# Scaling a norm's chunks in place of two buffers in an eight-core transformer layer

**Trace summary.** How to read it: one execution, slowest core, us unless ns; L and a number is a source line. 1 busy time by engine, 2 the same in 40 slices (tenths; PEclk the granted TensorE clock), 3 DMA queues, 4 the chain that set the end, 5 groups by cost and what they waited for, 6 DMA issues and landing times.

```text
span 1678.4 us, 25279 instructions; the slowest of 8 cores (1673.0 to 1678.4 us)
## 1 busy us (share of the span) xinstructions
PE 1517.8 (90%) x8548; PEld 693.4 (41%) x8548; DVE 948.3 (57%) x1646; ACT 493.0 (29%) x739; POOL 159.1 (9%) x235
## 2 busy tenths in 40 slices
PE   1679999999999996688888998999999999999998
PEld 1234444444444442233444444444334444444443
DVE  2256566555675565455546564455466666666666
ACT  2551111101111016665746566044421011111110
POOL 2231000000000013300000000021200000000000
PEclk9889999999999998799999899999999999999999
DMA  9905432344323422347325265574222222222005
GB/s 176 246 10 92 76 55 41 56 76 76 53 41 58 76 70 109 88 88 170 66 58 136 86 139 128 121 170 76 51 38 38 38 38 38 38 39 38 13 1 201
DMA packets 35786, 134.68 MB, mean 80 GB/s; under 512 B 5072, under 2 KB 5200, under 8 KB 33616
## 3 DMA queue, kind: packets, MB, share of 16 engines
q0 software_dynamic: 22560, 79.88, 29.3%
q1 hardware_dynamic: 13104, 53.18, 9.4%
HBM read 191.95 MB, written 20.97 MB: 127 GB/s over the span
## 4 chain that ended last, share of the span: by engine, by line
PE 79%; DVE 6%; DMA 5%; issue 4%; ACT 4%; POOL 1%; DVEq 0%; ACTq 0%; POOLq 0%; SPq 0%
PE ps L815 48%; PE ps L864 18%; PE ps L1053 3%; DMA arena<-wts 3%; PE ps L1042 3%; DVE arena L1271 3%; PE ps L896 2%; PE ps L842 1%; ACT arena L1097 1%; PE ps L988 1%; PE ps L1011 1%; DMA arena<-xin 1%; DVE arena L1215 1%; POOL arena L1503 1%; DMA arena<-ebias 1%
## 5 line engine op out<-in xcount | busy, mean ns | idle before, releaser
L815 PE MATMUL ps<-arena 128*128 128x512 bf16 (+1 forms) x4096 | 919.2, 378 | 24.5 <-DMA arena<-wts 6.9
L815 PEld LDWEIGHTS ps<-arena 128*128 128x128 bf16 x4096 | 403.7, 100 | 485.8 <-issue 71.5
L1271 DVE SCALAR_TENSOR_TENSOR arena<-ps,arena 128x512 f32<-128x512 f32 (+1 forms) x792 | 512.6, 713 | 6.5 <-PE ps L864 6.1
L864 PE MATMUL ps<-arena 128*128 128x512 bf16 (+1 forms) x1584 | 381.2, 370 | 42.0 <-DVE arena L1271 23.7
L1108 ACT ACTIVATE arena<-ps 128x512 f32<-128x512 f32 (+1 forms) x198 | 113.5, 574 | 861.4 <-PE ps L815 861.3
L1263 DVE TENSOR_TENSOR arena<-arena,ps 128x512 bf16<-128x512 f32 (+1 forms) x198 | 130.3, 658 | 413.8 <-PE ps L815 386.9
L864 PEld LDWEIGHTS ps<-arena 128*128 128x128 bf16 x1584 | 144.0, 98 | 250.1 <-issue 114.6
L1488 POOL DMA_DIRECT2D arena<-wts x150 | 80.3, 540 | 1234.6 <-PE ps L815 1003.4
L1097 ACT ACTIVATE arena<-arena 128x512 bf16<-128x512 f32 (+1 forms) x108 | 80.4, 776 | 43.2 <-DVE arena L1215 23.3
L1215 DVE TENSOR_TENSOR arena<-arena 128x512 f32<-128x512 f32 (+1 forms) x92 | 60.9, 683 | 52.3 <-ACT arena L1088 36.1
L1173 ACT ACTIVATE arena<-ps 128x1024 bf16<-128x1024 f32 (+2 forms) x96 | 76.6, 829 | 20.6 <-PE ps L988 20.4
(11 more groups left out here) (85 smaller groups left out, 655.6 us busy)
## 6 DMA issues: line engine op xcount, KB each, us to landing
arena<-wts POOLq DMA_DIRECT2D x150, 512.0 KB, 8.1
arena<-xin SPq DMA_DIRECT2D x8, 1024.0 KB, 13.4
xspill<-arena SPq DMA_DIRECT2D x4, 2048.0 KB, 6.7
arena<-xspill SPq DMA_DIRECT2D x4, 2048.0 KB, 15.3
yoT<-arena SPq DMA_DIRECT2D x32, 256.0 KB, 2.1
arena<-ebias SPq DMA_DIRECT2D x12, 640.0 KB, 4.7
arena<-ebias SPq DMA_DIRECT2D x8, 768.0 KB, 4.9
nkT<-arena SPq DMA_DIRECT2D x8, 256.0 KB, 2.5
```

Of the source, the lines that this page charges most:

```text
L815: mm = e.matmul(bank_ap(b)[:, 0:n], lhsT=w[:, kc, cs], rhs=xnview(kc, t), start=kc == 0, stop=kc == 7)
L864: mm = e.matmul(bank_ap(bk)[:, 0:n], lhsT=w[:, jj, m * 128:(m + 1) * 128], rhs=HB[:, HB_TURN[which, b, t] % 2, jj, 0:n], start=jj == 0, st ...
L1271: e.scalar_tensor_tensor(out=xview(m, t), in0=bank_ap(BANK["dn", which, b, t, m])[:, 0:n], scalar=DER[:, 6 * which + 2, m, cond:cond + 1], ...
```

**Old kernel.**

| | before |
|---|---|
| time, median of 3 runs | 1683.85 us (1682.64 to 1684.1) |
| the profiled execution | 1680.3 us, span of its slowest core 1678.4 us |
| TensorE busy | 1517.8 us (90%) |
| VectorE busy | 948.3 us (57%) |
| ScalarE busy | 493.0 us (29%) |
| GpSimd busy | 159.1 us (9%) |
| chain that ended last | PE 79%, DVE 6%, DMA 5%, issue 4%, ACT 4%, POOL 1% |

**Reference program.**

```python
def rms_norm(x, g):
    xf = x.astype(jnp.float32)
    y = xf * lax.rsqrt(jnp.mean(xf * xf, axis=-1, keepdims=True) + EPS)
    return (y * g.astype(jnp.float32)).astype(x.dtype)

def modulate(h, shift, scale):
    return h * (1.0 + scale) + shift

def trunk_layer(x, mod, lp, k_ctx=None, v_ctx=None):
    sh1, sc1, g1, sh2, sc2, g2, sh3, sc3, g3 = mod
    h = modulate(rms_norm(x, lp['g_ff1']), sh1, sc1)
    x = x + 0.5 * g1 * swiglu(h, lp['w_ff1_in'], lp['w_ff1_out'])
    h = modulate(rms_norm(x, lp['g_mix']), sh2, sc2)
    proj = h @ lp['w_in']
...
    x = x + g2 * (merged @ lp['w_out'])
    h = modulate(rms_norm(x, lp['g_ff2']), sh3, sc3)
    x = x + 0.5 * g3 * swiglu(h, lp['w_ff2_in'], lp['w_ff2_out'])
    return x, k, v
```

**Patch.** NORMS 5 to 9 get `bufs=0`: a scaling writes its product over the chunk of x that it reads, and the modulation reads it there. For tiles 0 to 3 a scaling waits for the tile's copy to HBM in place of an earlier modulation; tile 4 has no copy, and its scaling waits for rstd alone. The first two scalings of norm 10, which keeps two buffers, lose their wait on norm 9's modulations.

```diff
-NORMS += [Norm(5 + t, 1, t, "pa", "vvvp", "a") for t in range(5)]
+NORMS += [Norm(5 + t, 1, t, "pa", "vvvp", "a", bufs=0) for t in range(5)]
...
+        def scaled(i, c):
+
+            nm = NORMS[i]
+            if nm.bufs == 0:
+                return xview(c, nm.tile)
+            return TB[nm.bufs][:, c % nm.bufs, 0:TT_ALL[nm.tile][1]]
...
         def scale_ready(q, i, c):
 
-            if NORMS[i].bufs == 2 and c >= 2:
+            if NORMS[i].bufs == 0 and NORMS[i].tile < 4:
+                q.wait_ge(spilled[NORMS[i].tile], 16)
+            elif NORMS[i].bufs == 2 and c >= 2:
                 q.wait_ge(*MOD_AT[i, c - 2])
-            elif NORMS[i].bufs == 2 and i >= 2:
+            elif NORMS[i].bufs == 2 and i >= 2 and NORMS[i - 1].bufs == 2:
                 q.wait_ge(*MOD_AT[i - 1, c + 6])
             q.wait_ge(sig["rstd"], i + 1)
...
-                e.activation(out=xnview(c, nm.tile), in_=TB[nm.bufs][:, c % nm.bufs, 0:n], func=AF.Identity,
+                e.activation(out=xnview(c, nm.tile), in_=scaled(i, c), func=AF.Identity,
...
-                e.tensor_tensor(out=TB[NORMS[i].bufs][:, c % NORMS[i].bufs, 0:n], in0=xview(c, NORMS[i].tile),
+                e.tensor_tensor(out=scaled(i, c), in0=xview(c, NORMS[i].tile),
                                 in1=RS[:, i % 2, 0:n], op=ALU.mult).then_inc(sig["sc_v"], 1)
```

More of the change, by code:

```diff
@@ L1224, in mod @@
                 q.wait_ge(*SC_AT[i, c])
-                e.tensor_scalar(out=xnview(c, nm.tile), in0=TB[nm.bufs][:, c % nm.bufs, 0:n],
+                e.tensor_scalar(out=xnview(c, nm.tile), in0=scaled(i, c),
                                 scalar1=DER[:, 3 * nm.stage + 1, c, cond:cond + 1],
```

**Forecast.** ScalarE's idle time in the norms was taken to lie on the path that sets the end. Gains of 6.3 (tiles 0 to 2), 1.2 (tile 3) and about 1 us (tile 4) sum to 8.5, shaded to 7.4: 1676.5 us, range 1671.5 to 1682.5.

**After the run.** About level: a run takes 0.33% more time than it did.

| | before | changed |
|---|---|---|
| time, median of 6 runs each | 1683.34 us | 1688.98 us |
| ratio, 95% interval | | 1.0033 (1.0018 to 1.0048) |
| spans of the eight cores in the profiled execution | 1673.0 to 1678.4 us | 1679.2 to 1689.5 us |
| rstd of tile 0 to rstd of tile 4, median of the eight cores | 75.86 us (75.83 to 75.90) | 82.58 us (81.59 to 83.01) |
| rstd to last modulation: tiles 0, 1, 2 each / 3 / 4 | 9.36 / 9.08 / 9.10 us | 10.10 / 11.10 / 8.22 us |

The kernel got slower by 5.6 us; 1676.5 had been forecast. The last three rows are medians read from the traces of all cores: the stretch in which four of the five norms run is 6.7 us longer, and it varies by some tenths between cores, while whole spans vary by several us. So the stretch is the measure that the experiments are judged by.

What follows compares the result with a forecast made beforehand.

Steps and rivals of the forecast that it cites:

- the norm lies on the path that sets the end, by way of ScalarE's modulations: End of the first FFN: ScalarE's next gate activation follows the modulations, and TensorE stood 4.15 us until an eviction behind it.
- ScalarE's 0.80 us behind GpSimd's last chunk: A tile's norm: one of three ScalarE waits (0.45, 0.86, 0.80 us) expected to go, counted for tiles 0 to 2.
- starting all scalings at rstd takes 2.1 us off each of tiles 0 to 2: Norms of tiles 0 to 2: GpSimd's two chunks ready before ScalarE reaches them, saving 0.45 + 0.86 + 0.80 us per tile.
- VectorE may become the pacer: VectorE also evicts between the scalings, so the summed gain of 8.5 us was shaded to 7.4.
- a forecast gain of 6.3 us: Norms of tiles 0, 1 and 2 together: 2.1 us of ScalarE waits gone from each.
- the wait for the copy costs up to 0.9 us in tile 3 alone: Tile 3's first scaling waits for its copy to HBM: up to 0.9 us against about 2.1 gained, 1.2 net.
- About 1 us gained in tile 4: Tile 4, without a copy: ScalarE's 0.53 us behind GpSimd in one place, the same again likely elsewhere.
- The way named for a slower time: Scalings waiting for four copies, each landing 2 us late, block VectorE's evictions: about 1686 us; chance of slower 0.05.

**Why the prediction was wrong.**

The kernel took 5.6 us more, where 7.4 less had been forecast. The main cause: scalings on VectorE and the scalings and squares on GpSimd hold each other up when they run at once. Each scaling reads two tensors from SBUF. On VectorE one takes 0.69 us alone; in a norm of the changed kernel the median is 1.31 us and the longest 1.75. On GpSimd one takes 1.26 us alone and 1.71 to 1.78 beside VectorE. Two buffers had kept GpSimd waiting until a modulation was done, and so had kept them mostly apart. With the change GpSimd starts with VectorE at rstd, and its squares of the next tile follow sooner and meet the rest. The stretch with the norms (rstd of tile 0 to rstd of tile 4) grew from 75.86 to 82.58 us. With only GpSimd's scalings made to wait again, it took 75.24 us and the kernel 0.9993 of the time before (0.9968 to 1.0017). How the loss divides between GpSimd's scalings and its squares was not tested; in the changed kernel's trace the scalings held VectorE up by 1.5 us in a norm (two took 2.77 us, alone 1.28) and the squares by 1.9 (three took 3.75, alone 1.88).

- **That the norm lies on the path that sets the end, by way of ScalarE's modulations: right for tiles 0 and 1, not for tile 2.** A longer norm made the stretch longer on every core. In tiles 0 and 1 a gate activation stands behind the modulations and TensorE waits for what follows it. In tile 2 no gate activation follows, and TensorE went on as soon as VectorE evicted behind its last scaling, 7.64 us after rstd and with the change 9.28; ScalarE's 0.80 us behind GpSimd's last chunk, counted as a gain there, lay off the path.
- **That starting all scalings at rstd takes 2.1 us off each of tiles 0 to 2: wrong, and this is the step that failed.** It let GpSimd's chunks be ready early and took every scaling to last as long as before, as if the two engines could scale at once at no price. ScalarE's idle time behind GpSimd did go, but each tile took 10.10 us from rstd to its last modulation in place of 9.36, with ScalarE now behind VectorE. The trace of before had the warning: of six scalings on VectorE one took 1207 ns and not 690, the one beside GpSimd. With eight buffers in place of two, nothing written in place and no wait for a copy, the same three tiles took 10.10 us again and the stretch 80.23.
- **"VectorE may become the pacer", for which 1.1 us had been taken off the gain: right in kind, far too small.** With the early start in tiles 0 to 2 alone (the kernel with eight buffers), a forecast gain of 6.3 us was a loss of 4.4 in the stretch. The three norms themselves hold 2.2 of it (3 x 0.74), and 1.0 lies between the last modulation of tile 2 and the next rstd (7.00 us after 6.03), where VectorE's later evictions set the pace. Another 1.3 lies between the norms of tiles 0 to 2, with TensorE at a lower granted clock: between tiles 0 and 1 of the changed kernel 0.66 after 0.73, and the sixteen matmuls before the next rstd took 4.65 us after 3.62. Why the clock was lower stays open. TensorE's idle times ahead of it were placed differently, but were no longer in sum. Nor does it go with the collision alone: those two stretches together took 24.37 us before, 25.72 with eight buffers and 24.56 with GpSimd paced, but also 25.08 to 25.39 with all scalings on VectorE.
- **That the wait for the copy costs up to 0.9 us in tile 3 alone: right in place and nearly in size.** The first scaling of tile 3 waited on five of eight cores, by 0.73 to 1.28 us, and no other tile waited. What was missed is tile 3's own collision: on the three cores that didn't wait, tile 3 took 10.33 us from rstd to its last modulation, after 9.08 before, and with its two buffers given back the median fell from 11.10 to 9.10. Where GpSimd was paced and the wait kept, tile 3 took 8.79 us at the median, and the copy was in time on five of eight cores.
- **About 1 us gained in tile 4: right.** It went from 9.10 to 8.22 us. Its chunks have half the length, and its last three scalings had VectorE to themselves (0.42 us each).
- **The way named for a slower time, copies that block VectorE's evictions and 1686 us: the time came out on that side, for another reason.** The chance of 0.05 for slower was too low, as the collision was in none of the terms.

In the Trainium skill, the page "SBUF — State Buffer", section "Who interferes with whom", states that a VectorE instruction with two inputs in SBUF contends with a GpSimd instruction that reads SBUF. The section "SBUF: two separate sides" of the same page states that whichever of the two starts first keeps the shared ports for its whole instruction, and that the other is blocked. The traces agree: with GpSimd paced, a scaling that began 0.07 us behind GpSimd's of 1.26 us took 1.75 us, close to the 1.19 that were left and 0.69 of its own (1.88). In the kernel before, the one that began 0.61 us behind took 1.21, close to 0.65 and 0.69 (1.34). Where both engines had more to do, both were slowed. The section "Who interferes with whom" also says that a VectorE instruction with at most one SBUF input, outside the modes that use both of its ports, doesn't contend, and here the eviction that reads PSUM and SBUF kept its 0.74 us beside GpSimd.

**What to carry to other kernels.**

A wait between two engines can be what keeps their operands' traffic apart: before one takes it away, look for the instruction that already overlaps and compare its duration with its neighbours'. An instruction that is held up at SBUF shows in the profile as a longer instruction and not as idle time, so spread within one group (here 682 to 1207 ns) is worth a look, even where the mean is as expected. Letting the faster engine run ahead and pacing the slower one took the loss away here (0.9993 of the time before), and giving all scalings to the faster took most of it (1.0008); neither was faster than before beyond its interval. And the end of a norm is where the next engine on the path goes on, which need not be its last instruction: in tile 2 it was VectorE's last scaling, not ScalarE's last modulation.

**What the runs showed of the hardware.**

- Six multiplications on VectorE and two on GpSimd, of 128x512 float32 with both inputs in SBUF, held VectorE for 7.45 us in all when they started at once and squares on GpSimd followed, for 4.65 when GpSimd was mostly apart; eight on VectorE alone took 6.3 us, with one of 1.53 us beside a square on GpSimd.
- A square on GpSimd (float32 in, bfloat16 out) took 1.04 us alone and 1.35 to 1.49 us beside scalings on VectorE.
- A copy of 2048 KB from SBUF to HBM landed after 6.2 to 8.4 us in all six kernels where no weight load was issued while it ran, and after 9.4 to 11.7 us on the eight cores where two weight loads of 512 KB were issued from 0.1 us behind it. So scalings in GpSimd's queue may also have kept its loads apart from the copy; that was not tested by itself.
